# Expert weights in transfers of four ring places instead of two

## Chip, cores, metric

One core of one Trainium2 chip. The metric is the device time of one execution in microseconds. Everything is fp32.

## What is computed

The reference is a first block (a mixer with gated delta recurrences and a Fourier mix, then a hierarchical mixture of experts) and a second block of two layers (attention, memory attention, convolutional feed-forward). The change touches only how the expert weights reach the chip. Cut to that:

```python
def moe_ffn(h, ...):                      # h: 256 tokens x 1024
    ...                                   # top-1 of 4 groups, top-2 of its 8 experts
    def expert_block(args):
        xb, e = args
        hid = jax.nn.silu(xb @ w_gate[e]) * (xb @ w_up[e])   # 1024 x 512 each
        return hid @ w_down[e]                               # 512 x 1024
```

There are 32 experts, each with three matrices of 2 MB, 192 MB together (201.3 million bytes). All of them are read, whatever the routing gives.

## The kernel before

All large weights lie in one DRAM tensor `stream` of slots, each 128 partitions x 2048 floats (1 MB, 8192 bytes a partition). On the chip they go through `ring`, 12 slots (`SLOTS`), filled by transfers that SP issues in program order and emptied by TensorE. Two semaphores govern a slot: `full[i]`, which the transfer raises by 16 when it has landed and on which TensorE waits (`arrive_moe`, line 1297), and `free`, a count of all slots that TensorE is done with, on which SP waits before it issues the transfer into a slot (`twos`, line 525, and `one`, line 532). A release is carried by the next matmul that has no other semaphore to raise.

The stream begins with 38 slots (`S_PRE`) for the first stage, then come the experts: 16 pairs of experts, 12 slots a pair, so each place j of a pair (0 to 11) always falls on the same place of the ring, `(BASE + j) % SLOTS` with BASE 4. In a pair the places 0 to 7 hold gate and up matrices, 8 to 11 the down matrices. Two pairs make a quad, and there are 8 quads (function `quad`, line 1286); the first is written out, the other seven are a hardware loop. In a quad TensorE does, for its first pair: two jobs of gate/up (two slots each, one of either expert), a product for keys and values of the memory with the weights in `kvw`, two more jobs, another such product, scatter and transposes, then two jobs of down (two slots each). For its second pair: four gate/up jobs, gather and transposes, two down jobs. Every job releases its two slots at its end.

Before the change the host lays neighbouring slots in twos (`side_by_side`, line 3235): the data of places j and j+1 are adjacent within a partition, so one transfer moves both with 16384 bytes a partition. SP waits until both slots are free, TensorE waits once for both. A pair is six such transfers. Per quad one slot `kvw` (8192 bytes a partition, `quad_kv`, line 519) is loaded too; it stands in SP's order ahead of the quad's expert loads and waits for the second memory product of the quad before. The start is irregular: places 0 to 2 of pair 0 go to other buffers (`extra` and a part of the arena), place 3 is loaded alone, and so are places 2 and 3 of pair 1; places 8 to 11 of pair 0 go to ring places that the first stage uses to its end. After the experts, the second block's slots come one by one (9 places, line 588 on).

SP's order at the start is lines 546 to 556: third slot of pair 0, place 3, twos at 4 and 6; for pair 1 place 0 (two) and 2; twos at 8 and 10 of pair 0; then `kvw`, place 3 of pair 1, twos at 4 to 10 of pair 1, and the loop over quads.

Of the kernel before, what the change touches and what calls it, by code (L numbers as in the profile page):

```python
# [18 lines left out]
P = 128  # L19
# [3 lines left out]
KC = D // P  # L23
# [6 lines left out]
SLOT = 2048  # L30
SLOTS = 12
# [9 lines left out]
PAIRS = NEXP // 2  # L41
# [7 lines left out]
XSLOTS = 3  # L49
# [10 lines left out]
S_PRE = S_MOD_A + S_IN + S_MOD_B + S_OUT  # L60
BASE = 4
N_FIRST = 9 * KC + 16 * KC + 9 * 12
S_MOE = S_EXP * NEXP
# [59 lines left out]
def trunk_kernel(nc, stream, par_d, row_d, cst_d, dft_d, xc_d, mem_d, pos_d, sguw_d, out_d):  # L123
    ctx = ExitStack()
    with ctx:
# [6 lines left out]
        ring = sb("ring", [P, SLOTS, SLOT])  # L132
# [8 lines left out]
        extra = sb("extra", [P, 4096])  # L141
# [159 lines left out]
        def pre_fills(slot):  # L301

            return max(pre_turn(n) for n in range(S_PRE) if pre_slot(n) == slot)
# [20 lines left out]
        xslots = [extra[:, 0:SLOT], extra[:, SLOT:2 * SLOT], arena[:, 19456:19456 + SLOT]]  # L324
# [39 lines left out]
        full = [sem(f"slot_full{i}") for i in range(SLOTS)]  # L364
        free = sem("slots_free")
# [29 lines left out]
        full_x = sem("slots_full_extra")  # L395
# [90 lines left out]
        @block.sync  # L486
        def _(sp):

            sp.dma_start(par[:, 0:N_FIRST], par_d[:, 0:N_FIRST]).then_inc(ld_first, 16)
            sp.dma_start(cst[:, 0:C_FIRST], cst_d[:, 0:C_FIRST]).then_inc(ld_first, 16)  # L490
            for n in (0, 1, 2, 3, 4, S_MOD_A, 5, 6, 7):
                sp.dma_start(ring[:, n, :], stream[n]).then_inc(full[n], 16)
            sp.dma_start(cst[:, C_FIRST:], cst_d[:, C_FIRST:]).then_inc(ld_cst, 16)
            sp.dma_start(row[:, :], row_d).then_inc(ld_cst, 16)
            sp.dma_start(ring[:, S_MOD_A + 1, :], stream[S_MOD_A + 1]).then_inc(full[S_MOD_A + 1], 16)
            sp.dma_start(par[:, N_FIRST:], par_d[:, N_FIRST:]).then_inc(ld_par, 16)
            for n in range(S_MOD_A + 2, SLOTS):
                sp.dma_start(ring[:, n, :], stream[n]).then_inc(full[n], 16)
            sp.dma_start(extra[:, 0:2 * SLOT], stream.rearrange("(k e) p n -> k (e p n)", e=2)[S_PRE // 2]
                         .rearrange("(p n) -> p n", p=P)).then_inc(full_x, 16)  # L500
            for n in range(SLOTS, S_PRE):
                sp.wait_ge(free, pre_slot(n) + 1 if n < SLOTS + BASE else n - BASE + 1)
                sp.dma_start(ring[:, pre_slot(n), :], stream[n]).then_inc(full[pre_slot(n)], 16)

            def moe_slot(j):
                return ring[:, (BASE + j) % SLOTS, :]

            wide = stream.rearrange("(k e) p n -> k (e p n)", e=2).rearrange("k (p n) -> k p n", p=P)

            def moe_two(j):  # L510

                at = (BASE + j) % SLOTS
                return ring[:, at:at + 2, :].rearrange("p a n -> p (a n)")

            def expert_one(at, j):

                return wide[at + (S_PRE + j) // 2][:, j % 2 * SLOT:j % 2 * SLOT + SLOT]

            def quad_kv(g, done):

                if done is not None:
                    sp.wait_ge(kv_ps, done)
                sp.dma_start(kvw, stream[g + (S_PRE + S_MOE)]).then_inc(kv_full, 16)

            def twos(js, at, freed):

                for j in js:
                    if freed is not None:
                        sp.wait_ge(free, freed + (S_PRE + j + 2 - SLOTS))
                    sp.dma_start(moe_two(j), wide[at + (S_PRE + j) // 2]).then_inc(full[(BASE + j) % SLOTS], 16)  # L530

            def one(j, at, freed=None):

                if freed is not None:
                    sp.wait_ge(free, freed + (S_PRE + j + 1 - SLOTS))
                sp.dma_start(moe_slot(j), expert_one(at, j)).then_inc(full[(BASE + j) % SLOTS], 16)

            def first_two():

                sp.dma_start(extra[:, 0:2 * SLOT], wide[S_PRE // 2]).then_inc(full_x, 16)  # L540

            def first_third():

                sp.dma_start(xslots[2], expert_one(0, 2)).then_inc(full_x, 16)

            sp.wait_ge(o_ps, 2)
            first_third()
            one(3, 0)
            twos(range(4, SLOTS - BASE, 2), 0, None)
            twos((0,), SLOTS // 2, None)  # L550
            one(2, SLOTS // 2)
            twos(range(SLOTS - BASE, SLOTS, 2), 0, 0)
            sp.wait_ge(norm_ok, 8)
            quad_kv(0, None)
            one(3, SLOTS // 2, SLOTS)
            twos(range(4, SLOTS, 2), SLOTS // 2, SLOTS)
            with sp.Fori(0, QUADS - 1) as i:
                quad_kv(i + 1, i * 2 + 2)
                for p in (2, 3):
                    twos(range(0, SLOTS, 2), i * SLOTS + p * SLOTS // 2, i * (2 * SLOTS) + p * SLOTS)  # L560
            sp.wait_ge(rounds_ok, 1)
            rounds = sp.value_load(rounds_i[0:1, 0:1], min_val=1, max_val=T // SLOTN)
            with sp.If(rounds > 1):
                with sp.Fori(1, rounds) as r:
                    sp.wait_ge(kv_ev, r * (2 * QUADS))
                    first_two()
                    first_third()
                    one(3, 0, r * S_MOE)
                    twos(range(4, SLOTS, 2), 0, r * S_MOE)
                    twos((0,), SLOTS // 2, r * S_MOE)  # L570
                    one(2, SLOTS // 2, r * S_MOE)
                    quad_kv(0, r * (2 * QUADS))
                    one(3, SLOTS // 2, r * S_MOE + SLOTS)
                    twos(range(4, SLOTS, 2), SLOTS // 2, r * S_MOE + SLOTS)
                    with sp.Fori(0, QUADS - 1) as i:
                        quad_kv(i + 1, r * (2 * QUADS) + i * 2 + 2)
                        for p in (2, 3):
                            twos(range(0, SLOTS, 2), i * SLOTS + p * SLOTS // 2,
                                 r * S_MOE + i * (2 * SLOTS) + p * SLOTS)

            n2 = S_ALL - S_LATE

            def late_slot(j):
                return ring[:, (BASE + j) % SLOTS, :]

            for j in range(LATE):
                sp.wait_ge(free, rounds * S_MOE + (S_PRE + j + 1 - SLOTS))
                sp.dma_start(late_slot(j), stream[S_LATE + j]).then_inc(full2[j], 16)
            with sp.Fori(0, n2 // LATE - 1) as r:
                for j in range(LATE):  # L590
                    sp.wait_ge(free2, r * LATE + (j + 1))
                    sp.dma_start(late_slot(j), stream[r * LATE + (S_LATE + LATE + j)]).then_inc(full2[j], 16)
            for m in range(n2 // LATE * LATE, n2):
                sp.wait_ge(free2, m - LATE + 1)
                sp.dma_start(late_slot(m % LATE), stream[S_LATE + m]).then_inc(full2[m % LATE], 16)
# [145 lines left out]
        def _(pe):  # L741
            pend = [0]
            pos = [0]
# [279 lines left out]
            for n in range(32):  # L1023
                for p in range(2):
                    lo, hi = slice(64 * p, 64 * p + BLK), slice(64 * p + BLK, 64 * p + 2 * BLK)
# [10 lines left out]
            for d in range(2):  # L1036
                for m in range(16):
                    n = 8 * (m // 4) + 4 * d + m % 4
                    out = bank(5 + d, 16, BLK)
                    for p in range(2):  # L1040
                        lo, hi = slice(64 * p, 64 * p + BLK), slice(64 * p + BLK, 64 * p + 2 * BLK)
# [244 lines left out]
            def quad(r, i, i0, first=False):  # L1286
# [5 lines left out]
                for q in range(2):  # L1292
                    def at(k, c):

                        return r * (PAIRS * k) + i * (2 * k) + ((2 * i0 + q) * k + c)

                    def arrive_moe(j):

                        pos = (BASE + j) % SLOTS
                        if first and j == 3:  # L1300
                            pe.wait_ge(full[pos], r * 32 + 16 * (pre_fills(pos) + q + 1))
                        elif j >= XSLOTS:
                            if j % 2 == 0:
                                pe.wait_ge(full[pos], at(16, 16 * (pre_fills(pos) + 1)))
                        elif first and q == 0:
                            pe.wait_ge(full_x, r * 32 + 32)
                            return xslots[j].rearrange("p (c n) -> p c n", c=KC)
                        elif j != 1:
                            pe.wait_ge(full[pos], r * (16 * (PAIRS - 1)) + i * 32 + (16 * (2 * i0 + q) + 16 * pre_fills(pos)))
                        return ring[:, pos, :].rearrange("p (c n) -> p c n", c=KC)  # L1310

                    def turn_hidden():
# [1921 lines left out]

def side_by_side(t):

    return t.reshape(-1, 2, P, SLOT).transpose(0, 2, 1, 3).reshape(-1, P, SLOT)


# [110 lines left out]
```

## Time and profile before

| | |
|---|---|
| median of 3 runs | 1697.6 us (1697.52 to 1700.46) |
| profiled execution | 1697.33 us, its span 1695.5 us |
| busy in the span | PE 1644.6 us (97%), DVE 935.2, ACT 418.6, POOL 172.4 |
| DMA | 383.62 MB, mean 226 GB/s |
| transfers to the ring | 93 of 2048 KB, 161 of 1024 KB |

The span is what the trace covers; the execution's own time is 1.83 us more. PE is TensorE's matmuls, PEclk its granted clock as a share of full speed. GB/s is what the 16 DMA engines moved in a stretch, DMA the share of time in which they had packets. All positions are microseconds from the start of the span. Quads 0 to 7 begin near 294, 352, 410, 468, 530, 591, 652 and 713, and the last ends near 772.

### The profile page before, as it was taken

To read this page: it belongs to the slowest core of one execution; us is meant where nothing else is said; L and a number is where in the kernel's file an instruction comes from. 1 tells how busy PE (TensorE), PEld (TensorE's weight loads), DVE (VectorE), ACT (ScalarE), POOL (GpSimd) and SP (SyncE) were. 2 spreads that over 40 slices of the span, in tenths; PEclk is the share of its full clock that TensorE was granted. 3 is DMA by queue.
4 is the path that set the end of the run, shared out by engine and by line. 5 is a ranking of instruction groups with operands and counts; after the bars stand their busy time and mean duration, and the time that the engine had idled before them with its cause. 6 is when DMAs were issued, how large, how long until landed. Compare 5 with 4: busy or idle time off the path is not lost.

```text
span 1695.5 us, 29693 instructions
## 1 busy us (share of the span) xinstructions
PE 1644.6 (97%) x12372; PEld 1340.3 (79%) x12372; DVE 935.2 (55%) x1997; ACT 418.6 (25%) x928; POOL 172.4 (10%) x134
## 2 busy tenths in 40 slices
PE   7999999999999999999999999999999999999997
PEld 4677778666666666567977988999989688899997
DVE  4899435223222312315464546999665643599985
ACT  3653221110011011012163322222033632322201
POOL 1021001100000000000000002332100010033331
PEclk9999999999999999999999999999999999999999
DMA  9311676699999999997432424444544232244420
GB/s 398 146 61 66 250 294 251 254 430 426 428 428 429 429 428 428 429 429 298 150 125 79 143 103 149 163 164 171 175 154 151 75 125 100 102 172 174 167 84 26
DMA packets 40136, 383.62 MB, mean 226 GB/s; under 512 B 4576, under 2 KB 4832, under 8 KB 5856
## 3 DMA queue, kind: packets, MB, share of 16 engines
q1 hardware_dynamic: 38736, 376.89, 56.1%
q10 hardware_dynamic: 1296, 5.24, 0.8%
q8 instruction: 77, 1.26, 0.3%
q14 instruction: 27, 0.22, 0.0%
HBM read 381.07 MB, written 1.05 MB: 225 GB/s over the span
## 4 chain that ended last, share of the span: by engine, by line
PE 89%; DMA 6%; ACT 2%; DVE 2%; issue 1%; ACTq 0%; DVEq 0%; SPq 0%
PE ps L752 85%; DMA ring<-in_stream 5%; PE ps L750 2%; PE ps L809 1%; DMA xT<-in_xc 1%; PE ps L1446 0%; ACT arena L2357 0%; DVE arena L2491 0%; ACT arena L2340 0%; DVE arena L2494 0%; ACT arena L2364 0%; DVE small L2491 0%; ACT arena L1997 0%; DVE xT L2491 0%; DVE arena L2497 0%
## 5 line engine op out<-in xcount | busy, mean ns | idle before, releaser
L752 PE MATMUL ps<-arena,ring 128*128 128x128 f32 (+2 forms) x2768 | 487.7, 330 | 4.6 <-DVE arena L2497 1.1
L752 PE MATMUL ps<-ring,arena 128*64 128x256 f32 (+5 forms) x3168 | 475.8, 414 | 9.2 <-DMA ring<-in_stream 6.3
L752 PEld LDWEIGHTS ps<-arena,ring 128*128 128x128 f32 x2768 | 404.6, 191 | 64.0 <-issue 33.8
L752 PE MATMUL ps<-arena 128*128 128x128 f32 (+5 forms) x3434 | 442.9, 288 | 6.4 <-DVE arena L2902 2.8
L752 PEld LDWEIGHTS ps<-arena 128*128 128x128 f32 (+3 forms) x3434 | 406.9, 191 | 30.8 <-issue 18.7
L752 PEld LDWEIGHTS ps<-ring,arena 128*64 128x64 f32 (+1 forms) x3168 | 286.2, 149 | 175.8 <-issue 97.0
L2491 DVE TENSOR_TENSOR arena<-arena,ps 128x256 f32<-128x256 f32 (+2 forms) x288 | 110.3, 403 | 228.8 <-ACT arena L2213 221.8
L618 POOL TENSOR_TENSOR arena<-arena 128x512 f32<-128x512 f32 x22 | 30.3, 1377 | 972.7 <-ACT arena L2250 645.2
L2497 DVE SCALAR_TENSOR_TENSOR arena<-arena,par 128x255 f32<-128x255 f32 (+1 forms) x282 | 125.7, 488 | 4.1
L2902 DVE COPY arena<-ps 32x512 f32<-32x512 f32 x128 | 87.9, 687 | 60.2 <-PE ps L752 58.9
L2491 DVE TENSOR_TENSOR arena<-arena 128x256 f32<-128x256 f32 (+2 forms) x120 | 71.6, 613 | 75.1 <-ACT arena L1918 36.0
L618 POOL TENSOR_TENSOR arena<-ring 128x512 f32<-128x512 f32 x62 | 90.3, 1460 | 198.7 <-DVE arena L2497 106.0
L752 PE MATMUL ps<-extra,arena 128*128 128x128 f32 (+2 forms) x672 | 93.5, 285 | 0.0
L752 PEld LDWEIGHTS ps<-extra,arena 128*128 128x128 f32 (+1 forms) x672 | 83.1, 189 | 1.8
L2971 DVE COPY arena<-ps 128x128 f32<-128x128 f32 x68 | 19.7, 289 | 115.2 <-PE ps L752 115.2
L2491 DVE TENSOR_TENSOR arena<-ring 128x512 f32<-128x512 f32 x102 | 76.5, 750 | 0.8
L2491 DVE TENSOR_TENSOR arena<-arena,ring 128x512 f32<-128x512 f32 x82 | 75.6, 922 | 2.2
L2467 ACT ACTIVATE arena<-arena,par 128x256 f32<-128x256 f32 x80 | 43.7, 593 | 115.4 <-DVE arena L2491 115.4
L750 PE MATMUL ps<-cst,arena 128*128 128x128 f32 (+1 forms) x384 | 55.0, 275 | 6.9 <-DVE arena L2494 5.9
L2213 ACT ACTIVATE arena<-ps 128x512 f32<-128x512 f32 x16 | 9.6, 597 | 210.0 <-PE ps L752 210.0
L2491 DVE TENSOR_TENSOR arena<-ring,arena 128x512 f32<-128x512 f32 x82 | 59.6, 726 | 2.7
L750 PEld LDWEIGHTS ps<-cst,arena 128*128 128x128 f32 (+1 forms) x384 | 44.1, 141 | 13.5 <-ACT arena L2364 10.7
(217 smaller groups left out, 1153.4 us busy)
## 6 DMA issues: line engine op xcount, KB each, us to landing
ring<-in_stream SPq DMA_DIRECT2D x93, 2048.0 KB, 22.3
ring<-in_stream SPq DMA_DIRECT2D x161, 1024.0 KB, 4.8
arena<-in_stream SPq DMA_DIRECT2D x9, 1024.0 KB, 18.5
extra<-in_stream SPq DMA_DIRECT2D x1, 2048.0 KB, 29.2
arena<-in_xc ACTq DMA_DIRECT2D x1, 1024.0 KB, 6.3
xT<-in_xc ACTq DMA_DIRECT2D x1, 1024.0 KB, 10.8
arena<-in_mem ACTq DMA_DIRECT2D x1, 1024.0 KB, 4.8
out_y<-xT ACTq DMA_DIRECT2D x2, 512.0 KB, 2.6
```

Source lines behind the costliest of these rows:

```text
L618: return nc.gpsimd.tensor_tensor(out, a, b, op)
L750: i = nc.tensor.transpose(out, lhsT, rhs)
L752: i = nc.tensor.matmul(out, lhsT, rhs, start=start, stop=stop, skip_group_check=skip)
L809: mi = nc.tensor.matmul(mod_at(i)[q:q + 32, 0:T], silu_c[:, c, :], wB(s, c, 0, T), start=c < 4, stop=c >= 4, tile_position=(0, q))
L2213: A_(sg, bank(2, 512), ACT.Silu).then_inc(sg_ok, 1)
L2467: a = A_(ca[:, q, k, :], cb[:, q, k, :] if i else bank(2 + k // 2, 2, T)[:, k % 2, :], ACT.Identity, bias=PR(f"fbias{l}")[:, ch:ch + 1], s ...
L2491: return V.tensor_tensor(out, a, b, op)
L2497: return V.scalar_tensor_tensor(out, a, s1, b, op0, op1)
L2902: ins = V.tensor_copy(ytok[to:to + TSLOT, t, 512 * o:512 * o + 512], bank(2 + o, 512)[lo:lo + TSLOT, :])
L2971: link(V.tensor_copy(first_p[:, w], m[:, 0, :]))
```

## The change

The host lays slots in fours, so that places j to j+3 (j = 0, 4, 8) are adjacent in a partition, 32768 bytes. Where SP issued `twos` at 0 and 2 (4 and 6, 8 and 10), it now issues one transfer of four slots, and waits until all four are free. TensorE waits at j = 0, 4, 8 alone, each time for all four. The irregular loads at the start stay one or two slots: place 3 of pair 0, places 0 and 1, 2, and 3 of pair 1. The code for further rounds is changed in the same way; here one round runs. The loads of `kvw` and of the second block are as before.

```diff
+            wide = stream[S_PRE:S_PRE + S_MOE].rearrange("(k e) p n -> k (e p n)", e=4).rearrange("k (p n) -> k p n", p=P)
+            def places(j, n):
+                at = (BASE + j) % SLOTS
+                return ring[:, at:at + n, :].rearrange("p a n -> p (a n)")
...
-            def twos(js, at, freed):
-                for j in js:
-                    if freed is not None:
-                        sp.wait_ge(free, freed + (S_PRE + j + 2 - SLOTS))
-                    sp.dma_start(moe_two(j), wide[at + (S_PRE + j) // 2]).then_inc(full[(BASE + j) % SLOTS], 16)
+            def some(j, n, at, freed=None):
                 if freed is not None:
-                    sp.wait_ge(free, freed + (S_PRE + j + 1 - SLOTS))
-                sp.dma_start(moe_slot(j), expert_one(at, j)).then_inc(full[(BASE + j) % SLOTS], 16)
+                    sp.wait_ge(free, freed + (S_PRE + j + n - SLOTS))
+                lo = j % 4 * SLOT
+                sp.dma_start(places(j, n), wide[at + j // 4][:, lo:lo + n * SLOT]).then_inc(full[(BASE + j) % SLOTS], 16)
...
             sp.wait_ge(o_ps, 2)
             first_third()
-            one(3, 0)
-            twos(range(4, SLOTS - BASE, 2), 0, None)
-            twos((0,), SLOTS // 2, None)
-            one(2, SLOTS // 2)
-            twos(range(SLOTS - BASE, SLOTS, 2), 0, 0)
+            some(3, 1, 0)
+            some(4, 4, 0)
+            some(0, 2, SLOTS // 4)
+            some(2, 1, SLOTS // 4)
+            some(8, 4, 0, 0)
             sp.wait_ge(norm_ok, 8)
             quad_kv(0, None)
-            one(3, SLOTS // 2, SLOTS)
-            twos(range(4, SLOTS, 2), SLOTS // 2, SLOTS)
+            some(3, 1, SLOTS // 4, SLOTS)
+            for j in (4, 8):
+                some(j, 4, SLOTS // 4, SLOTS)
             with sp.Fori(0, QUADS - 1) as i:
                 quad_kv(i + 1, i * 2 + 2)
                 for p in (2, 3):
-                    twos(range(0, SLOTS, 2), i * SLOTS + p * SLOTS // 2, i * (2 * SLOTS) + p * SLOTS)
+                    for j in (0, 4, 8):
+                        some(j, 4, i * (SLOTS // 2) + p * SLOTS // 4, i * (2 * SLOTS) + p * SLOTS)
...
                     def arrive_moe(j):
                         pos = (BASE + j) % SLOTS
-                        if first and j == 3:
-                            pe.wait_ge(full[pos], r * 32 + 16 * (pre_fills(pos) + q + 1))
-                        elif j >= XSLOTS:
-                            if j % 2 == 0:
-                                pe.wait_ge(full[pos], at(16, 16 * (pre_fills(pos) + 1)))
...
+                        elif j == 0:
                             pe.wait_ge(full[pos], r * (16 * (PAIRS - 1)) + i * 32 + (16 * (2 * i0 + q) + 16 * pre_fills(pos)))
+                        elif j % 4 == 0:
+                            pe.wait_ge(full[pos], at(16, 16 * (pre_fills(pos) + 1)))
...
 def side_by_side(t):
-    return t.reshape(-1, 2, P, SLOT).transpose(0, 2, 1, 3).reshape(-1, P, SLOT)
+    return t.reshape(-1, 4, P, SLOT).transpose(0, 2, 1, 3).reshape(-1, P, SLOT)
```

## Rows read from the trace of the kernel before

**Rows 1.** The page, busy tenths and rate of the DMA in 40 slices of 42.4 us
```profile
DMA  9311676699999999997432424444544232244420
GB/s 398 146 61 66 250 294 251 254 430 426 428 428 429 429 428 428 429 429 298 150 125 79 143 103 149 163 164 171 175 154 151 75 125 100 102 172 174 167 84 26
```

**Rows 2.** Windows by quad: stretch, us, busy of five engines, PEclk, DMA share, GB/s
```profile
294.10:352.20 58.10, 58.10 (x445) 37.83 (x444) 17.20 (x34) 5.72 (x8) 10.38 (x12) 1.00 0.70 283
410.40:468.50 58.10, 58.10 (x447) 37.78 (x446) 16.28 (x26) 5.72 (x8) 0.00 (x0) 1.00 1.01 428
529.70:590.90 61.20, 59.88 (x444) 38.80 (x444) 15.81 (x26) 5.72 (x8) 0.00 (x0) 0.97 1.01 428
590.90:652.10 61.20, 58.42 (x444) 38.24 (x444) 16.79 (x26) 5.72 (x8) 0.00 (x0) 1.00 1.01 428
652.10:713.30 61.20, 59.88 (x444) 38.70 (x444) 15.84 (x26) 5.72 (x8) 0.00 (x0) 0.97 1.01 428
713.30:772.70 59.40, 58.36 (x444) 38.24 (x444) 15.00 (x24) 7.01 (x9) 0.00 (x0) 1.00 1.01 426
```

**Rows 3.** What TensorE waited for, 434 to 770 us: total, times, longest
```profile
PE ps L752 <- DMA ring<-in_stream: 6.3, 4, 1.8
```

**Rows 4.** DMA packets in three stretches: 590 to 638, 650 to 702, 768 to 786
```profile
DMA packets 1412, 20.58 MB, mean 429 GB/s; under 512 B 156, under 2 KB 156, under 8 KB 156
...
DMA packets 1527, 22.28 MB, mean 429 GB/s; under 512 B 167, under 2 KB 167, under 8 KB 167
...
DMA packets 1041, 7.58 MB, mean 421 GB/s; under 512 B 116, under 2 KB 116, under 8 KB 116
```

**Rows 5.** Windows before and after the issue at 324.40, columns as rows 2
```profile
321.50:325.20 3.70, 3.70 (x20) 1.28 (x18) 1.61 (x3) 0.00 (x0) 0.00 (x0) 1.00 0.00 0
345.00:440.00 95.00, 95.00 (x710) 61.37 (x712) 24.66 (x39) 10.25 (x14) 0.00 (x0) 1.00 1.01 427
```

**Rows 6.** Timeline of SP's transfers, 262 to 339: first issue, to end of last
```profile
265.15 17.01 SPq L530 DMA_DIRECT2D ring<-in_stream  x2
285.48 0.33 SPq L523 DMA_DIRECT2D arena<-in_stream  x1
...
308.94 0.33 SPq L530 DMA_DIRECT2D ring<-in_stream  x1
...
324.40 3.33 SPq L530 DMA_DIRECT2D ring<-in_stream  x2
328.11 0.35 SPq L523 DMA_DIRECT2D arena<-in_stream  x1
```

**Rows 7.** Tile ring, 283 to 770 us: issue to landing of all its transfers
```profile
DMA to landing us min/median/max: 5.2/22.3/27.1
```

**Rows 8.** Timeline of TensorE in one undisturbed quad: start, duration, what
```profile
352.23 7.13 PE L752 MATMUL ps<-ring,arena 128*64 128x256 f32 x64
359.29 3.72 PE L752 MATMUL ps<-arena 128*128 128x256 f32 x16
362.94 7.13 PE L752 MATMUL ps<-ring,arena 128*64 128x256 f32 x64
...
377.99 20.90 PE L752 MATMUL ps<-ring,arena 128*64 128x512 f32 x160
...
403.03 7.09 PE L752 MATMUL ps<-ring,arena 128*64 128x512 f32 x32
```

**Rows 9.** Timeline of TensorE, last quad, its beginning and its end
```profile
713.35 3.67 PE L752 MATMUL ps<-ring,arena 128*64 128x256 f32 x32 [1.34 <-DMA ring<-in_stream]
718.01 3.67 PE L752 MATMUL ps<-ring,arena 128*64 128x256 f32 x32 [0.99 <-issue]
...
765.36 7.09 PE L752 MATMUL ps<-ring,arena 128*64 128x512 f32 x32
772.37 0.38 PE L752 MATMUL ps<-cst 128*128 128x1 f32 x2
```

**Rows 10.** TensorE's clock after the wait at 527.8: window, then timeline
```profile
527.90:533.40 5.50, 3.69 (x20) 2.23 (x22) 3.33 (x6) 0.00 (x0) 0.00 (x0) 0.69 1.01 429
...
529.71 8.81 PE L752 MATMUL ps<-ring,arena 128*64 128x256 f32 x64 [1.82 <-DMA ring<-in_stream]
```

More of the change, by code:

```diff
@@ L498, in _ @@
                 sp.dma_start(ring[:, n, :], stream[n]).then_inc(full[n], 16)
-            sp.dma_start(extra[:, 0:2 * SLOT], stream.rearrange("(k e) p n -> k (e p n)", e=2)[S_PRE // 2]
-                         .rearrange("(p n) -> p n", p=P)).then_inc(full_x, 16)
+            wide0 = stream[S_PRE:S_PRE + 4].rearrange("e p n -> (e p n)").rearrange("(p n) -> p n", p=P)
+            sp.dma_start(extra[:, 0:2 * SLOT], wide0[:, 0:2 * SLOT]).then_inc(full_x, 16)
             for n in range(SLOTS, S_PRE):
@@ L506, in moe_slot @@
                 return ring[:, (BASE + j) % SLOTS, :]
-            wide = stream.rearrange("(k e) p n -> k (e p n)", e=2).rearrange("k (p n) -> k p n", p=P)
-            def moe_two(j):
+            wide = stream[S_PRE:S_PRE + S_MOE].rearrange("(k e) p n -> k (e p n)", e=4).rearrange("k (p n) -> k p n", p=P)
+            def places(j, n):
                 at = (BASE + j) % SLOTS
-                return ring[:, at:at + 2, :].rearrange("p a n -> p (a n)")
-            def expert_one(at, j):
-                return wide[at + (S_PRE + j) // 2][:, j % 2 * SLOT:j % 2 * SLOT + SLOT]
+                return ring[:, at:at + n, :].rearrange("p a n -> p (a n)")
             def quad_kv(g, done):
@@ L523, in quad_kv @@
                 sp.dma_start(kvw, stream[g + (S_PRE + S_MOE)]).then_inc(kv_full, 16)
-            def twos(js, at, freed):
-                for j in js:
-                    if freed is not None:
-                        sp.wait_ge(free, freed + (S_PRE + j + 2 - SLOTS))
-                    sp.dma_start(moe_two(j), wide[at + (S_PRE + j) // 2]).then_inc(full[(BASE + j) % SLOTS], 16)
-            def one(j, at, freed=None):
+            def some(j, n, at, freed=None):
                 if freed is not None:
-                    sp.wait_ge(free, freed + (S_PRE + j + 1 - SLOTS))
-                sp.dma_start(moe_slot(j), expert_one(at, j)).then_inc(full[(BASE + j) % SLOTS], 16)
+                    sp.wait_ge(free, freed + (S_PRE + j + n - SLOTS))
+                lo = j % 4 * SLOT
+                sp.dma_start(places(j, n), wide[at + j // 4][:, lo:lo + n * SLOT]).then_inc(full[(BASE + j) % SLOTS], 16)
             def first_two():
-                sp.dma_start(extra[:, 0:2 * SLOT], wide[S_PRE // 2]).then_inc(full_x, 16)
+                sp.dma_start(extra[:, 0:2 * SLOT], wide[0][:, 0:2 * SLOT]).then_inc(full_x, 16)
             def first_third():
-                sp.dma_start(xslots[2], expert_one(0, 2)).then_inc(full_x, 16)
+                sp.dma_start(xslots[2], wide[0][:, 2 * SLOT:3 * SLOT]).then_inc(full_x, 16)
             sp.wait_ge(o_ps, 2)
             first_third()
-            one(3, 0)
-            twos(range(4, SLOTS - BASE, 2), 0, None)
-            twos((0,), SLOTS // 2, None)
-            one(2, SLOTS // 2)
-            twos(range(SLOTS - BASE, SLOTS, 2), 0, 0)
+            some(3, 1, 0)
[3 more added lines that the diff above has]
+            some(8, 4, 0, 0)
             sp.wait_ge(norm_ok, 8)
             quad_kv(0, None)
-            one(3, SLOTS // 2, SLOTS)
-            twos(range(4, SLOTS, 2), SLOTS // 2, SLOTS)
+            some(3, 1, SLOTS // 4, SLOTS)
+            for j in (4, 8):
+                some(j, 4, SLOTS // 4, SLOTS)
             with sp.Fori(0, QUADS - 1) as i:
@@ L567, in _ @@
                     first_third()
[L568 to L571, printed above, removed]
+                    some(3, 1, 0, r * S_MOE)
+                    for j in (4, 8):
+                        some(j, 4, 0, r * S_MOE)
+                    some(0, 2, SLOTS // 4, r * S_MOE)
+                    some(2, 1, SLOTS // 4, r * S_MOE)
                     quad_kv(0, r * (2 * QUADS))
-                    one(3, SLOTS // 2, r * S_MOE + SLOTS)
-                    twos(range(4, SLOTS, 2), SLOTS // 2, r * S_MOE + SLOTS)
+                    some(3, 1, SLOTS // 4, r * S_MOE + SLOTS)
+                    for j in (4, 8):
+                        some(j, 4, SLOTS // 4, r * S_MOE + SLOTS)
                     with sp.Fori(0, QUADS - 1) as i:
@@ L577, in _ @@
                         for p in (2, 3):
-                            twos(range(0, SLOTS, 2), i * SLOTS + p * SLOTS // 2,
-                                 r * S_MOE + i * (2 * SLOTS) + p * SLOTS)
+                            for j in (0, 4, 8):
+                                some(j, 4, i * (SLOTS // 2) + p * SLOTS // 4,
+                                     r * S_MOE + i * (2 * SLOTS) + p * SLOTS)
             n2 = S_ALL - S_LATE
@@ L1299, in arrive_moe @@
                         pos = (BASE + j) % SLOTS
-                        if first and j == 3:
-                            pe.wait_ge(full[pos], r * 32 + 16 * (pre_fills(pos) + q + 1))
-                        elif j >= XSLOTS:
-                            if j % 2 == 0:
-                                pe.wait_ge(full[pos], at(16, 16 * (pre_fills(pos) + 1)))
[L1305 to L1308, printed above, removed]
+                        if first and j < 4:
+                            if q == 0 and j < XSLOTS:
+                                pe.wait_ge(full_x, r * 32 + 32)
+                                return xslots[j].rearrange("p (c n) -> p c n", c=KC)
+                            if j == 0:
+                                pe.wait_ge(full[pos], r * (16 * (PAIRS - 1)) + 16 * (pre_fills(pos) + 1))
+                            elif j > 1:
+                                pe.wait_ge(full[pos], r * (16 * (j - 1)) + 16 * (pre_fills(pos) + q + j - 2))
+                        elif j == 0:
                             pe.wait_ge(full[pos], r * (16 * (PAIRS - 1)) + i * 32 + (16 * (2 * i0 + q) + 16 * pre_fills(pos)))
+                        elif j % 4 == 0:
+                            pe.wait_ge(full[pos], at(16, 16 * (pre_fills(pos) + 1)))
                         return ring[:, pos, :].rearrange("p (c n) -> p c n", c=KC)
```

## The prediction

> **What bounds the kernel now.** I read the slices first: TensorE is busy 97% of the span, but in slices 8 to 17 the DMA has no room left, 426 to 430 GB/s in every one, while afterwards it moves 26 to 175 (298 in the slice in which it changes) [rows 1]. These slices are the expert stage. Read by quad, the stage falls in two [rows 2]: the early quads take 58.1 us with TensorE busy all of it, so that is TensorE's own time for a quad; quads 4 to 6 take 61.2 us, and the DMA share is 1.01 at 428 GB/s in each. A quad's data is 24 expert slots and one kv slot, 25 x 1.0486 = 26.2 MB, and 26.2 MB in 61.2 us is 428 GB/s: these quads last as long as their data. TensorE starts ahead because the ring was full, loses the lead at 3.1 us a quad, and then waits [rows 3]. A faster stream is worth at most the excess over 58.1 of the five late quads (quad 3 included), from 468.5 to 772.7: 304.2 - 5 x 58.1 = 13.7 us.
>
> **How fast a transfer of four is.** The price of a transfer is read where transfers queue back to back. With 16 KB packets the trace shows 20.58 MB in 48 us and 22.28 MB in 52, together 428.6 GB/s; with 8 KB packets, the second block's first slots, 7.58 MB in 18 us, 421.1 GB/s [rows 4]. So two slots take 2.097/0.4286 = 4.893 us and one takes 2.490: joining two transfers saved 2 x 2.490 - 4.893 = 0.087 us, a fixed part of each transfer (eight packets for each of 16 engines, whatever their size, and a completion). If four slots again pay it once, they take 9.786 - 0.087 = 9.699 us, 432 GB/s. The bounds: nothing (the cost then goes with bytes from 16 KB on): 9.786. At best the step in rate repeats, 428.6 + 7.5 = 436.1 GB/s: 9.618, a saving of 0.168. I take 0.087, since a fixed part is what the packet count leaves unchanged.
> The Trainium skill, "DMA: Bandwidth & Descriptors", section "Where 436 GB/s comes from", gives a ceiling of 435.2 GB/s for the ports into SBUF; the trace's 428.6 lies below it. By that page four slots could not take less than 9.638 us, and the sum below would be 2.3 us lower, still no gain.
>
> **Where the saving counts.** Only in the stretch in which the DMA never pauses. It begins with the issue at 324.40: just before, the share of the DMA is 0, and from 345 on it is 1.01 [rows 5]. It matters until places 0 to 3 of the last quad's first pair (pair 14) are there. In it lie places 8 to 11 of pair 1, twelve whole pairs (2 to 13), and places 0 to 3 of pair 14: 1 + 36 + 1 = 38 groups of four, with seven kv slots that don't change. Saving: 38 x 0.087 = **3.3 us** (bounds 0 and 6.4).
>
> **What is lost at the start of the stretch.** Places 8 and 9 of pair 1 are issued at 324.40, when the first down job of pair 0 has released them; 10 and 11 follow, the issues of both ending at 327.73, so the second is at 327.40 [rows 6]. The queue is empty then. One transfer of four waits for the second release: the saturated stretch starts at 327.4, **3.0 us later**. A queue that is always full never makes this up. The other joined waits cost nothing: places 8 to 11 of pair 0, before at 265.15 and 281.83, now all at 281.8, take 9.7 us and 2.7 more (the shortest landing, 5.2, less the 2.5 of one slot) [rows 7], to 294.2, and are first read at 319.9 (294.1 + 25.8, as below). The kv slot issued at 285.48 [rows 6] stands behind them and comes near 296.5; its first reader comes 7.06 us into the quad, at 301.2, so some 4.5 us of cover is left. Were it gone, the excess would go one for one into a quad that later has to wait for data anyway. Places 4 to 7 of pair 1 (308.94 before, now with their second half some 3.5 later) land near 325 and are read near 334.
>
> **What is lost at the end.** Now TensorE waits at a quad's first job for places 0 and 1 and at its second for 2 and 3: in the last quad job 0 starts at 713.35 and job 1 at 718.01, though job 0 needs only 3.53 us (two jobs from 352.23 to 359.29) [rows 8, 9]. So places 2 and 3 landed shortly before 718.0, and they set the end: from there to 772.4 TensorE runs through. With one transfer job 0 can't start before that moment either. The rest of the quad follows rigidly, so the end comes one job later: **3.5 us**. This is paid once, not per quad: in the quads between, the DMA is the bound and does not care when TensorE works.
> That nothing else waits is seen from the needs inside the quad [rows 8]: counted from its start, places 4 to 7 are read at 10.7 (362.94), 8 to 11 at 25.8 (377.99), the second pair's 0 to 3 at 32.8, 4 to 7 at 39.7, 8 to 11 at 50.8 (403.03). The data comes at 9.7, 19.4, 29.1, 38.8 and 48.5, in time each, the closest by 0.9 us.
>
> **Sum.** 3.0 + 3.5 - 3.3 = +3.2 us at the end of the expert stage, and I add 0.2 because the group of four must be complete on all 16 engines, whereas the old second wait hid part of the loop's start. From 772 on all depends on TensorE (the DMA falls to 150 GB/s and a load under 0.6), so the whole shift reaches the end. SP's and TensorE's saved waits and issues run beside busy engines and are worth 0. Against the profiled execution, 1697.33 us (span 1695.5): 1700.7. The median, 1697.6, is 0.3 above it, so **1701.0 us**.
>
> **Rivals.**
> *No faster stream.* If a 32 KB row costs what two 16 KB rows cost (cut in two underneath, say), only the losses stay: +6.7, 1704.3 us. For: nothing larger than 16 KB is in the trace. Against: the step from 8 to 16 KB did pay.
> *The clock falls in the last quad.* After the wait of 1.9 us at 527.8, the stretch to 533.4 was granted 0.69 of full clock, partly 1.2 instead of 2.4 GHz, and four slots' gate/up took 8.8 us instead of 7.1: 1.7 us [rows 10]. Quads 4 and 6 show it (0.97), quads 5 and 7, with two waits of 1.3 and 1.0, don't [rows 2, 9]. After the change a quad's data takes 6 x 9.699 + 2.49 = 60.7 us, so one wait of 2.6 us stands at each quad's start, or 0.9 after a quad with a slow clock, by which falls come in every second quad. In quads 2 to 6 a fall is absorbed by the next wait; in quad 7 it isn't: +1.7, 1702.7 us. The first wait of over 2 us should be quad 2's, which makes 2, 4, 6 the slow ones as now; that speaks against.
> *The queue runs dry.* The ring is now three groups. Places 8 to 11 of a quad's second pair need those of the first, released at 32.8, issued and flowing by 34.4; the group ahead leaves the queue at 4 x 9.7 = 38.8 less the time by which data leads TensorE's start, at most those 2.7: 36.1. The margin is 1.7 us, and a slow clock takes it. From there on each us short is a pause; 1 us in each of five quads makes +8, 1706 us.
> *Faster.* Fewer, larger transfers free more than I read. It wins by over 0.2% once 38 groups save 3.0 + 3.5 + 0.2 + 3.4 = 10.1 us, 0.266 each: a group of four in 9.52 us, 440 GB/s, three times my fixed part. If the group fell under (58.1 - 2.5)/6 = 9.27 us, every wait would go and the time with it by 13.7: 1683.9. For: the DMA truly bounds, and each issue's cost is seen only from one step. Against: the last doubling gave 7.5 GB/s, this needs 11 or more.
> The Trainium skill, same page, section "Measured (HBM→SBUF, 128 partitions, SWDGE, issued from GpSimd)", rates 1 MB transfers at 78% of peak and 16 MB at 97%, which would be for this rival. The trace does not agree where it counts: 1 MB transfers that queue already run at 421 GB/s.
>
> **How the numbers follow.** A measurement of this kernel tells 0.2%, 3.4 us, from no change; my forecast lies right at that edge. Chances: the forecast as worked out 0.50 (its own range 1699.5 to 1702.5), more saving, up to 6.4 us (+0.3 to +2) 0.07, no faster stream 0.13, clock 0.15, dry queue 0.07, faster 0.08. Slower by over 0.2%: 0.13 + 0.15 + 0.07 and 0.22 of the forecast's 0.50, 0.57. Within: the other 0.28 and 0.07, 0.35. Faster: 0.08. The range runs from the end of the larger saving, 1697.9, to 1705.0, past "no faster stream"; outside lie faster and the dry queue, and corners.
>
> **What would show it.** Right: quads 3 to 6 at 60.7 us and 432 GB/s in the late quads; one wait at each quad's start and none at its second job; the issue of pair 1's last four near 327.4; the last quad's first job near 718.0, end of the stage near 776; the rest of the span as long as before. Wrong: quads still at 61.2 (no faster stream), a DMA share under 1 within quads 3 to 7 (dry), PEclk under 1 in quad 7 (clock), quads at 60 us or less (faster), or a tail after the stage of another length.

## The result and the profile after the change

| | before | after |
|---|---|---|
| median | 1698.36 us (12 runs) | 1702.77 us (12 runs) |
| ratio | | 1.0030, 95% interval 1.0020 to 1.0039 |
| span of the profiled execution | 1695.5 us | 1700.8 us |
| expert stage, first expert matmul to the last small product of quad 7 | 294.10 to 772.37, 478.3 us | 295.64 to 779.31, 483.7 us |

The change costs 0.3%: 5.1 us by the ratio, 4.4 by the medians. In the two profiled executions the expert stage is 5.4 us longer. What lies before it is 1.5 us longer and what lies behind it 1.6 us shorter; these two go with where the clock happened to fall in each execution (in the profile before there is a slow stretch just behind the stage, in the one after there is one near 17 us), and they cancel. So the stage is what I compare from here on. The expectations of e1 to e8 count it to the end of that last product, 0.3 us later than the table (478.6 and 484.0); those of e9 to e12 count as the table does. Three of the executions below (one of e10, two of the kernel before) took 2472 to 5047 us, for a reason that no trace shows, and the ratios leave them out.

The slices of the page, after, look as before (rows 1), but in the saturated part the rate is no longer even:

```profile
DMA  9311676599999999997432333444444232344420
GB/s 397 145 53 73 241 296 255 223 432 431 427 432 424 431 424 434 432 430 292 158 124 75 126 120 133 170 172 174 167 146 164 75 118 106 101 172 174 164 86 26
```

The windows by quad say more (columns as in rows 2):

```profile
295.60:354.70 59.10, 58.24 (x445) 37.78 (x444) 18.31 (x35) 5.72 (x8) 10.46 (x12) 1.00 0.68 278
354.70:415.80 61.10, 58.22 (x446) 37.99 (x446) 18.29 (x29) 5.72 (x8) 0.00 (x0) 1.00 1.01 432
415.80:478.10 62.30, 59.89 (x446) 38.80 (x446) 15.89 (x25) 5.72 (x8) 0.00 (x0) 0.97 1.00 427
478.10:538.80 60.70, 59.52 (x444) 38.41 (x444) 15.07 (x25) 5.72 (x8) 0.00 (x0) 0.98 1.00 426
538.80:599.70 60.90, 58.24 (x446) 38.01 (x446) 17.77 (x28) 5.72 (x8) 0.00 (x0) 1.00 1.01 433
599.70:660.70 61.00, 59.85 (x445) 38.75 (x446) 14.85 (x24) 5.72 (x8) 0.00 (x0) 0.97 0.99 425
660.70:721.50 60.80, 58.20 (x445) 37.97 (x446) 17.72 (x28) 5.72 (x8) 0.00 (x0) 1.00 1.00 431
```

Three quads have a PEclk under 1, and just these have 425 to 427 GB/s; the others from quad 1 on have 431 to 433. The larger packets do stream faster than the 428 of rows 2, but where TensorE's clock falls, part of the gain can be lost. How much of that reaches TensorE is read from the landings: a window's GB/s counts all bytes, a landing is the last of a group's, and for that TensorE waits. In a queue that never empties, a group of four lands 9.71 us after the transfer ahead of it, a transfer of two 4.89 us, of one 2.48 us. Two groups of the late quads came later than that. In quad 2 the one issued at 450.93 landed 11.3 us after the group ahead (issued at 435.92, landed 18.4 us later), 1.6 us too late:

```profile
ring<-in_stream SPq DMA_DIRECT2D x1, 4096.0 KB, 14.7
```

In quad 5 the one issued at 634.81 landed 10.0 us after the group ahead, 0.3 us too late. In quad 3, whose rate is low too, none was late. The lengths of the quads say the same: 62.3, 60.7 and 61.0 us, with 60.8 for an undisturbed quad. Such a late landing is called a pause below; they sum to 1.9 us. TensorE's waits, all of them at the first job of a quad, in its timeline (some are left out here; compare rows 9):

```profile
415.78 8.81 PE L747 MATMUL ps<-ring,arena 128*64 128x256 f32 x64 [2.88 <-DMA ring<-in_stream]
...
478.08 8.47 PE L747 MATMUL ps<-ring,arena 128*64 128x256 f32 x64 [2.41 <-DMA ring<-in_stream]
...
538.83 7.13 PE L747 MATMUL ps<-ring,arena 128*64 128x256 f32 x64 [1.21 <-DMA ring<-in_stream]
...
599.66 8.81 PE L747 MATMUL ps<-ring,arena 128*64 128x256 f32 x64 [2.63 <-DMA ring<-in_stream]
...
721.49 7.13 PE L747 MATMUL ps<-ring,arena 128*64 128x256 f32 x64 [2.60 <-DMA ring<-in_stream]
...
779.31 0.38 PE L747 MATMUL ps<-cst 128*128 128x1 f32 x2
```

The second wait within a quad (718.01 in rows 9) is gone, the first is up to 2.9 us instead of 1.3 to 1.8, and the last quad now takes 779.31 - 721.49 = 57.8 us from job 0, where it took 772.37 - 718.01 = 54.4 us from job 1: 3.5 us, one job. At the start of the stretch (compare rows 6) pair 1's last group is one issue, at its end, 329.28 - 0.33 = 328.95; less the 1.54 by which this execution's stage starts later that is 327.41, where the first half went at 324.40:

```profile
313.93 15.35 SPq L526 DMA_DIRECT2D ring<-in_stream  x2
329.65 0.35 SPq L519 DMA_DIRECT2D arena<-in_stream  x1
```

### The profile page after: what moved, and what is told of

It is laid out like the page before. It is cut to its first block, busy times and chain, and to the rows that moved or that the text cites. A ratio compares the mean times of both kernels' runs of the same rounds, so it can differ in the third digit from the quotient of the medians.

```text
span 1700.8 us, 29482 instructions
## 1 busy us (share of the span) xinstructions
PE 1644.9 (97%) x12372; PEld 1339.2 (79%) x12372; DVE 935.3 (55%) x1997; ACT 418.6 (25%) x928; POOL 172.0 (10%) x134
## 4 chain that ended last, share of the span: by engine, by line
PE 87%; DMA 9%; ACT 2%; DVE 2%; issue 1%; ACTq 0%; SPq 0%; DVEq 0%
PE ps L747 83%; DMA ring<-in_stream 8%; PE ps L745 2%; PE ps L804 1%; DMA xT<-in_xc 1%; PE ps L1443 0%; ACT arena L2354 0%; DVE arena L2488 0%; ACT arena L2337 0%; DVE arena L2491 0%; ACT arena L2361 0%; DVE small L2488 0%; ACT arena L1994 0%; DVE xT L2488 0%; DVE arena L2494 0%
## 5 line engine op out<-in xcount | busy, mean ns | idle before, releaser
L747 PE MATMUL ps<-ring,arena 128*64 128x256 f32 (+5 forms) x3168 | 476.5, 415 | 13.7 <-DMA ring<-in_stream 13.7
L745 PEld LDWEIGHTS ps<-cst,arena 128*128 128x128 f32 (+1 forms) x384 | 44.1, 142 | 13.6 <-ACT arena L2361 10.7
## 6 DMA issues: line engine op xcount, KB each, us to landing
xT<-in_xc ACTq DMA_DIRECT2D x1, 1024.0 KB, 10.6
```

What stands on the lines that cost most here:

```text
L745: i = nc.tensor.transpose(out, lhsT, rhs)
L747: i = nc.tensor.matmul(out, lhsT, rhs, start=start, stop=stop, skip_group_check=skip)
```

## The experiments

Theory: three terms, later start (+3.0), a wait for four slots at the end (+3.5), a faster stream (about -3), and, from the windows by quad, a fourth that I had only as a rival: the queue runs dry behind a slow clock. Rivals: the layout itself, other causes of the uneven rate, no gain of rate at all. All kernels keep the host's layout in fours. A function `four` issues a group whole or in two halves, by a table of (pair of the quad, group); TensorE waits for each half at its first job. The code below is in excerpts: e1's against the changed kernel, e2's against e1, e10's against e9, the others' against the changed kernel with this function and both tables empty.

| kernel | edit | stage, us | ratio to before (95%) |
|---|---|---|---|
| after | | 483.7 | 1.0030 (1.0020 to 1.0039) |
| e1 | all in twos | 477.9 | 0.9997 (0.9989 to 1.0006) |
| e2 | twos, waits of fours | 485.1 | 1.0044 (1.0031 to 1.0057) |
| e3 | start in twos | 479.9 | 1.0023 (1.0014 to 1.0032) |
| e4 | first group in twos | 482.8 | 1.0026 (1.0016 to 1.0036) |
| e5 | last group in twos | 482.3 | 1.0028 (1.0018 to 1.0038) |
| e6 | kv slot earlier | 479.3 | 1.0015 (1.0005 to 1.0024) |
| e7 | products in the wait | 481.8 | 1.0026 (1.0015 to 1.0037) |
| e8 | e3 + e4 + e6 | 478.0 | 0.9999 (0.9990 to 1.0008) |
| e9 | all twos, kv slot earlier | 475.6 | 0.9985 (0.9976 to 0.9994) |
| e10 | e9, four groups of a quad whole | 477.7 | 0.9995 (0.9986 to 1.0005) |
| e11 | first two groups in twos | 482.1 | 1.0023 (1.0014 to 1.0032) |
| e12 | e11 + e3 | 482.0 | 1.0016 (1.0007 to 1.0024) |

The stage is read from one profiled execution of each kernel, the ratio from 5 to 12 runs. The intervals reach 1.5 to 2.2 us to either side. Those of e1, e8, e9 and e10 lie clear under the changed kernel's, and that of e9 clear under 1. Those of all the others overlap the changed kernel's, so what these differ from it by rests on the stage alone.

**e1, the layout alone.**
```diff
+HALVED = ((0, 0), (0, 1), (0, 2), (1, 0), (1, 1), (1, 2))     # (pair of the quad, group)
+HALVED_0 = ((0, 1), (0, 2), (1, 1), (1, 2))                   # the same in quad 0
+            def four(q, j, at, freed=None, halved=HALVED):
+                if (q, j // 4) in halved:
+                    some(j, 2, at, freed)
+                    some(j + 2, 2, at, freed)
+                else:
+                    some(j, 4, at, freed)
```


> The host's layout in fours stays, but every group of the loop and of the start is moved in two transfers of two slots, with the waits of the kernel before (16384 bytes a partition at a pitch of 32768). Expert stage (first matmul of quad 0 to the last of quad 7): 478.6 us before, 484.0 after. Theory (transfer size and the joined waits are all there is): 478.6 again, late quads 61.2 us at 428 GB/s, ratio to before 1.000. Rival (the layout or addresses matter): the stage stays near 484 or differs from both.


477.9 us and no difference in the runs. Reading 16 KB pieces at a pitch of 32 KB costs nothing that shows; the change is its transfers and waits.

**e2, the waits without the packets.**
```diff
                 if (q, j // 4) in halved:
-                    some(j, 2, at, freed)
+                    some(j, 2, at, freed if freed is None else freed + 2)
                     some(j + 2, 2, at, freed)
...
                         elif j % 4 == 0:
                             pe.wait_ge(full[pos], at(16, 16 * (pre_fills(pos) + 1)))
+                            if halved_here(j):
+                                wait_second(j + 2)
```


> Waits of the change without its large packets: two transfers of two slots each, both issued only when all four slots are free, and TensorE waits for both before the first job. Theory (the larger packet gives 0.087 us a group, 38 groups): the changed kernel's stage 484.0 plus 3.3 = 487.3 us less what of its queue pauses a slower stream avoids (up to 2), late quads 61.2 at 428 GB/s. Rival (the rate gains nothing): 484.0.


485.1 us, at the low end. Three of its quads by windows:

```profile
478.00:539.20 61.20, 58.18 (x444) 37.96 (x444) 17.31 (x27) 5.72 (x8) 0.00 (x0) 1.00 1.01 428
539.20:600.50 61.30, 59.72 (x446) 38.52 (x446) 14.97 (x23) 5.72 (x8) 0.00 (x0) 0.98 1.01 427
600.50:661.70 61.20, 58.18 (x446) 37.94 (x446) 17.66 (x28) 5.72 (x8) 0.00 (x0) 1.00 1.01 428
```

61.2 us at 428 GB/s, the pace of before. So the waits alone cost 6.9 us (485.13 - 478.27), and the packets give back 1.5 of it net (485.13 - 483.67). That is less than 3.3 because the slower stream pauses less: one of its late landings is 0.4 us late, where the changed kernel lost 1.9. The joined packets' own gain, 2.8 us by e6 below, less these 1.5 us makes 1.3.

**e3, the start in twos.**
```diff
-HALVED_0 = ()
+HALVED_0 = ((1, 2),)
```


> The changed kernel, with only places 8 to 11 of pair 1 in two transfers, so that the saturated stretch starts one down job earlier. Theory: stage 484.0 - 3.0 = 481.0 us, the rest as in the changed kernel. Rival (a quad later has slack that swallows it): 484.0.


479.9 us in the profile, 3.8 less than after. 3.0 of it was expected, and its landings from 345 on are late by 1.1 us in all, against 2.2 in the changed kernel. The timed runs say less: ratio 1.0023 against 1.0030, 1.2 us, intervals overlapping. The term has the right sign and about the right size in the stage; the runs alone don't prove it.

**e4, the first group in twos.**
```diff
-HALVED = ()
+HALVED = ((0, 0),)
```


> The changed kernel, with places 0 to 3 of each later quad's first pair in two transfers, and TensorE waiting for the halves separately. Theory: the last job no longer comes one job later, -3.5; seven more transfers, +0.6; the waits at quad starts fall from 2.6 to two of 1.3 or less, so the clock falls less often and the queue pauses that follow it (2.4 us in all) shrink: stage 478.7 to 481.1 us. Rival (the wait at the end of the stream isn't the loss): 484.6.


482.8 us, a miss. The last quad in TensorE's timeline:

```profile
716.71 7.13 PE L757 MATMUL ps<-ring,arena 128*64 128x256 f32 x64
723.76 3.72 PE L757 MATMUL ps<-arena 128*128 128x256 f32 x16
729.74 8.81 PE L757 MATMUL ps<-ring,arena 128*64 128x256 f32 x64 [2.25 <-DMA ring<-in_stream]
```

The quad starts with no wait, and TensorE then waits 2.25 us for places 4 to 7, a group of four: the loss moved one group on, and the clock fell behind it in the last quad, 1.7 us that no later wait absorbs. What had to be seen is the whole list. Let a quad's data begin to stream at 0. Groups of four are there at 9.7, 19.4, 29.1, 38.8, 48.5 and 58.2; their first jobs come 0, 10.7, 25.8, 32.8, 39.7 and 50.8 into the quad (rows 8). So the quad can't start before 9.7, 8.7, 3.3, 6.0, 8.8 and 7.4: the largest counts. Halving only the first group leaves 8.8, for places 4 to 7 of the second pair. All in twos, the hardest is places 2 and 3, there at 9.8 and needed at 3.5: 6.3. That is my 3.5 us (9.7 - 6.3), but the first group alone holds only 0.9 of it. With that, e4 is 483.7 - 0.9 + 7 x 0.074 (more transfers) - 1.9 (e4's landings show no pause in the late quads) + 1.7 = 483.1, measured 482.8.

**e5, the last group in twos.**
```diff
-HALVED = ()
+HALVED = ((1, 2),)
```


> The changed kernel, with places 8 to 11 of each later quad's second pair in two transfers, so each half is issued as its own down job ends. In the changed kernel this group is the last before the kv slot and took 10.4 to 10.6 us instead of 9.7 in the three quads that began with a slow clock. Theory (the queue ran dry there, waiting for all four slots): the pauses go, -2.4, and seven more transfers cost 0.6: stage 482.2 us, every quad's data 60.8. Rival (the pauses come from elsewhere, another queue or the memory): 484.6, the pauses stay.


482.3 us, as expected (481.9 by the table's count). Its landings show no pause in any quad (0.15 us late in sum), though the clock fell in three. In the changed kernel this group took, by landings, 11.3, 9.7 and 10.0 us in its quads 2, 3 and 5, and not 10.4 to 10.6 in all three. For the second half of the group SP waits as long as before; what matters is that the first half is in the queue meanwhile.

**e6, the kv slot ahead.**
```diff
+            four(1, 4, SLOTS // 4, SLOTS, HALVED_0)
+            quad_kv(1, 2)
+            four(1, 8, SLOTS // 4, SLOTS, HALVED_0)
...
-                quad_kv(i + 1, i * 2 + 2)
...
                 for p in (2, 3):
                     for j in (0, 4, 8):
+                        if p == 3 and j == 8 and not last:
+                            quad_kv(i + 2, i * 2 + 4)
+                        four(p - 2, j, i * (SLOTS // 2) + p * SLOTS // 4, i * (2 * SLOTS) + p * SLOTS)
```


> The changed kernel, with the next quad's kv slot issued ahead of places 8 to 11 of the second pair instead of behind them, so 2.5 us more lie in the queue when it would run dry. Nothing else moves. Theory: the pauses go without a cost, stage 484.0 - 2.4 = 481.6 us. Rival (pauses from elsewhere): 484.0.


479.3 us, 2.0 better than expected after the 0.3 is counted. The quads, by windows:

```profile
411.50:472.30 60.80, 58.20 (x445) 37.99 (x446) 17.53 (x28) 5.72 (x8) 0.00 (x0) 1.00 1.00 432
472.30:533.10 60.80, 59.92 (x446) 38.84 (x446) 14.72 (x23) 5.72 (x8) 0.00 (x0) 0.97 1.01 432
533.10:593.80 60.70, 58.16 (x444) 37.92 (x444) 17.90 (x28) 5.72 (x8) 0.00 (x0) 1.00 1.00 430
593.80:654.60 60.80, 58.21 (x446) 37.99 (x446) 16.32 (x26) 5.72 (x8) 0.00 (x0) 1.00 1.00 432
654.60:715.40 60.80, 59.77 (x446) 38.62 (x446) 14.87 (x23) 5.72 (x8) 0.00 (x0) 0.97 1.01 432
```

Two quads with a slow clock keep 60.8 us and 432 GB/s, where after lost 5 GB/s, and no late quad pauses. A slow clock only costs the stream something if the queue is short when it comes. This is also the clean measure of the rate: five quads in 303.8 us, 60.77 each, against 61.21 before (three quads from 529.71 to 713.35, rows 2 and 9), so a joined group saves 0.44/6 = 0.074 us. And 5 x 60.77 against 721.49 - 415.78 = 305.7 us after: the pauses cost 1.9 us. The rest of e6's gain is at the start, in SP's timeline:

```profile
312.15 0.33 SPq L528 DMA_DIRECT2D ring<-in_stream  x1
315.50 0.33 SPq L521 DMA_DIRECT2D arena<-in_stream  x1
327.17 0.33 SPq L528 DMA_DIRECT2D ring<-in_stream  x1
```

The kv slot of quad 1 goes at 315.50, with its 2.5 us inside the time in which SP waits for slots, and no longer in the saturated stretch (328.11 before, 329.65 after). I had not foreseen that.

**e7, products in the wait.**
```diff
                     for j in range(4):
+                        if j == 0 and q == 0 and not first:
+                            idle_products(1, 8)
                         n = [arrive_moe(2 * j + e) for e in range(2)]
```


> The changed kernel, with eight products of constants (about 1.9 us) at the start of each later quad, ahead of the wait for its first group; their result is never read. Theory (a wait of over 2 us lets the clock fall, the slow job releases slots late, and the queue pauses): no slow clock within the stage, no pauses, stage 481.6 to 482.4 us although TensorE has 13 us more to do. Rival (clock and pauses unrelated): pauses stay, 484 or more. Rival (TensorE's time counts): 497.


481.8 us, as expected, with TensorE given some 13 us of work in vain (seven quads, 1.9 us each). The windows of its quads 3 and 4:

```profile
476.50:537.30 60.80, 60.09 (x460) 39.76 (x460) 16.34 (x26) 5.72 (x8) 0.00 (x0) 1.00 1.00 431
537.30:598.10 60.80, 60.13 (x462) 39.82 (x462) 16.32 (x26) 5.72 (x8) 0.00 (x0) 1.00 1.00 432
```

PEclk is 1.00 in every quad and the pauses of the late quads are gone. Together with e5 and e6 (slow clocks, no pause) this shows that a pause of the late quads needs both the slow clock and the group of four that waits for the release of all its slots. The two are not enough by themselves: quad 3 of the changed kernel had both and did not pause. That the pauses cost time rests on the stages, one execution each; the runs of e5 and e7 (1.0028 and 1.0026) can't be told from those of the changed kernel.

**e8, the three together.**


> Fours, except where the halves pay: pair 1's last group and the first group of each later quad in two transfers, and the kv slot ahead of the second pair's last group. Theory, terms added: 484.0 - 3.0 - 3.5 + 0.6 - 2.4 = 475.7 us for the stage, 2.9 under the kernel before, ratio 0.998. Rival (the terms overlap: with shorter waits there were few pauses left to remove): 475.7 to 478, ratio 0.998 to 1.000.


478.0 us, 478.3 by the count of the expectation, at the upper end of the rival: level with the kernel before. By the list of e4 the first group brings 0.9 and not 3.5, so 479.3 - 3.0 - 0.9 + 0.5 = 475.9. Of the other 2.1 us, 1.5 went into pauses of its early quads: the group of four issued at 387.37 landed 1.0 us late and the half behind it another 0.6. The clock had not fallen there. That the stream starts earlier, catches up with TensorE, and a group of four must then wait longer for slots in a full ring would fit; no run tests it. Some 0.6 us stays open.

**e9, all twos, kv slot ahead.** The edits of e1 and e6.


> All groups in twos (layout in fours), as the kernel before, but the next quad's kv slot issued ahead of places 8 to 11 of the pair before it. Its first one then goes at about 315.5, when the queue is empty, instead of into the saturated stretch. Theory (the kv slot ahead saved 2.5 us by using idle time, besides the pauses): stage 478.3 - 2.5 = 475.8 us, ratio to before 0.9985. Rival (all that the kv slot did was fill the pauses of the fours, which twos don't have): 478.3.


475.6 us, ratio 0.9985: this beats both kernels, the one before by 2.5 us (1.0 to 4.1 by the interval). In the stage it is 2.4 us under e1, which differs from it in the kv slots alone, and one kv slot's time is 2.48. SP's timeline at the start, then TensorE at the last quad:

```profile
315.30 0.33 SPq L521 DMA_DIRECT2D arena<-in_stream  x1
323.97 3.33 SPq L528 DMA_DIRECT2D ring<-in_stream  x2
...
710.22 3.67 PE L765 MATMUL ps<-ring,arena 128*64 128x256 f32 x32 [1.02 <-DMA ring<-in_stream]
714.89 3.67 PE L765 MATMUL ps<-ring,arena 128*64 128x256 f32 x32 [1.00 <-issue]
...
769.25 0.38 PE L765 MATMUL ps<-cst 128*128 128x1 f32 x2
```

The waits are short, none over 1.1 us, and the clock didn't fall once in the stage.

**e10, mixed sizes.**
```diff
-HALVED = ((0, 0), (0, 1), (0, 2), (1, 0), (1, 1), (1, 2))
+HALVED = ((0, 0), (0, 1))
```


> As e9, but in the later quads fours where neither TensorE's first jobs nor the start are behind them: places 8 to 11 of a quad's first pair, and all three groups of its second; twos elsewhere. Theory (four joined groups in each of seven quads, 0.087 us each, -2.4; no loss at the start or the end): stage 473.4 us, up to 1.4 more if the first fours meet a ring that is still full, ratio to before 0.997 to 0.998. Rival (joining still costs what it gains): 475.8 as e9.


477.7 us, worse than e9. By the list of e4 the second pair's places 4 to 7, still whole, put the quad's start at 8.8 instead of 6.3: +2.5, against 28 joined groups, -2.1. That makes 476.0; pauses in its first two quads took 1.3 (four landings late by 0.2 to 0.5 us), 0.4 is open. TensorE's timeline shows the waits where the list says, at the second pair, with none at a quad's start:

```profile
694.05 7.13 PE L765 MATMUL ps<-ring,arena 128*64 128x256 f32 x64 [1.75 <-DMA ring<-in_stream]
706.16 7.09 PE L765 MATMUL ps<-ring,arena 128*64 128x512 f32 x32 [0.77 <-DMA ring<-in_stream]
```

**e11, the first two groups in twos.** `HALVED = ((0, 0), (0, 1))` in the changed kernel.


> The changed kernel with the first two groups of each later quad (places 0 to 3 and 4 to 7 of the first pair) in twos. With the first alone (e4) TensorE waited 1.0 to 2.3 us for places 4 to 7 instead. Theory (a late group only moves the wait until the half is read on time everywhere): 483.7 - 3.5 + 14 x 0.087 - 2.4 (pauses) = 479.0 us, or 1.7 more with a slow clock in the last quad. Rival (the loss at the end isn't the granularity): 482 to 484.


482.1 us: a second miss of the same kind, written before I had made the list. The list gives 8.8 again: 483.7 - 0.9 + 1.0 - 1.9 = 481.9. The wait, at the second pair's third job:

```profile
757.45 7.13 PE L757 MATMUL ps<-ring,arena 128*64 128x256 f32 x64 [0.90 <-DMA ring<-in_stream]
```

**e12, e11 with the start in twos.**


> e11, with pair 1's last group in twos too, so that the stretch also starts as early as before the change; the kv slots stay in their old place in the order. Theory: 479.0 - 3.0 = 476.0 us for the stage, 2.3 under the kernel before, so that fours alone, placed well, are a small gain. Rival (earlier start is lost again to pauses with a ring that is still full): 476 to 478.


482.0 us, a miss of theory and rival both. With the list it should be 478.9. The clock fell in the last quad, whose job at 758.46 took 8.60 us instead of 7.13 (+1.5), and the early group issued at 387.78 landed 1.5 us late, which makes 481.9. The timed runs, ratio 1.0016, are a little kinder than this one profile.

## Why the forecast was right, and where not

The sign, the place and the range held: 1702.8 us against 1701.0, in 1697.9 to 1705.0, slower by over 0.2%. Of the 1.8 us between them, 0.8 is the kernel before, whose median over 12 runs is 1698.4 and not 1697.6.

- What bounds: right. Only the expert stage changed. TensorE lost 13.7 us in it waiting for the ring, and 4.7 in three slow jobs behind such waits (8.81, 8.47 and 8.81 us instead of 7.13), which the next waits took up.
- Later start, 3.0: right. 327.41 against 324.40 after the stage starts are aligned, and e3 takes 3.8 off the stage, though only 1.2 off the runs.
- One job later at the end, 3.5: right as a sum, 57.8 us from job 0 against 54.4 from job 1. My reason named only the first group. e4 and e11 showed that 0.9 of it belongs to that group alone; places 4 to 7 of both pairs stand 1.0 and 0.9 behind, which my own check of the needs had shown ("the closest by 0.9 us") without my seeing what it meant for a cure.
- Faster stream, 3.3: right in mechanism, 0.074 us a group instead of 0.087, so 38 x 0.074 = 2.8. The 0.087 came from 421 GB/s in one window of 18 us; by the landings of the kernel before, one slot takes 2.48 us and two 4.89, which is 0.07 for the first doubling as well. The clean quads take 60.8 us, as forecast (60.7). The no-gain rival is dead (e6 against e2). The ceiling of 435.2 GB/s that the Trainium skill gives ("DMA: Bandwidth & Descriptors", section "Where 436 GB/s comes from") was not reached or passed: 433 at most in a quad.
- The step that failed is the one on pauses. "The data comes ... in time each" holds for TensorE, but the other direction, slots free in time for the queue, stood only in the rival of the dry queue, with a margin of 1.7 us that "a slow clock takes". The prediction itself expected slow clocks in quads 2, 4 and 6, and yet its sum puts this term at nothing. Measured: into an empty queue a group of four lands 13.2 to 13.7 us after its issue, 3.5 to 4.0 beyond its own 9.7 (the prediction reckoned with 2.7, from one slot), so it has to be issued some 3.7 us before the group ahead lands. With full clock it was issued 5.1 us before (quads 4 and 6), a margin of 1.4. Behind a slow clock it was 3.4, 3.7 and 3.3 us (quads 2, 3 and 5), and the landings came 1.6, 0 and 0.3 us late, 1.9 in all. By these leads quad 2 should have lost about 0.3; why it lost 1.6 stays open.
- The clock: falls in quads 2, 3 and 5, not 2, 4, 6, and not in the last. The rival with its 1.7 us didn't happen in this execution; it did in e4 and, with 1.5, in e12. Four of the twelve runs of the changed kernel took 1706.0 to 1706.8 us at a granted clock of 0.992 to 0.993, the other eight 1700.5 to 1704.8 at 0.994 to 0.996; it may have happened there, which no trace shows. The wait that the prediction gives as 1.9 us is 1.82 in rows 10.
- The signs: the last quad's first job is at 719.95 after alignment, not near 718.0, and the stage ends at 777.8, not near 776. Both are later by about the 1.9 us of the pauses.
- The 0.2 added for all 16 engines: no run singles it out.

Sum by measured terms: 3.0 + 3.5 - 2.8 + 1.9 = 5.6 us, in the profiles 5.4, in the runs 5.1 by the ratio and 4.4 by the medians.

## What to carry to other kernels

Where transfers already queue back to back, joining two saves only the fixed part of one (0.07 us from 1 to 2 MB and from 2 to 4 here), and each wait becomes as coarse as the transfer: at the start of the stretch, at its end, and where the ring gives slots back. Before joining, list for every group when it is complete less when it is first read, and when its slots come free less when the queue needs them; the worst entry of the first list is the price at the end, and where the second is short by more than the lead that an issue needs, the stream can pause. Look first for transfers that can move into time in which the queue is empty: one 1 MB slot moved ahead was worth about 2.5 us, while the larger packets, with their waits, cost more than they saved.

## What was unexpected on the chip

- A slow clock of TensorE slowed the DMA: 425 to 427 GB/s instead of 431 to 433 in just the quads where it fell, through slots that were released late. The landings that TensorE waits for came late in two of the three. With more in the queue (e6) or finer releases (e5) it did nothing.
- The wait's length alone doesn't decide the fall. After 2.60 us at 721.49 the clock stayed full in the kernel after; after 1.82 us at 529.71 it fell in the one before (rows 10).

Not tried: twos with only those groups in fours that the list leaves room for (places 8 to 11 of the first pair and 0 to 3 of the second), with the kv slot ahead.
